# A PEER layer's turn from its up half to its down half: one-hots end five groups earlier, V's ring and the last four groups are reordered

## The chip, the core and the metric

The kernel is one Bass program on one core of a Trainium2 chip. The metric is the device time of one execution in microseconds (us), shown as the median of three runs. PE is TensorE (PEld its weight loads), DVE VectorE, ACT ScalarE, POOL GpSimd and SP SyncE, which here only issues DMAs.

## The reference, cut to what matters

One layer of an encoder runs over 576 tokens (512 of a prompt, 64 of a sample): an input projection with differential attention and a gated recurrence, cross-attention, and at the end PEER, a layer of 16384 experts that are single neurons. Only PEER and the final norm stand near the change:

```python
q = (xt @ w_pq).reshape(PEER_BLOCK, PK_HEADS, 2, PK_DHALF)
s1 = einsum('thd,hnd->thn', q[:, :, 0], k1)           # 8 heads, 128 keys each half
s2 = einsum('thd,hnd->thn', q[:, :, 1], k2)
t1, i1 = top_k(s1, 16); t2, i2 = top_k(s2, 16)
cand = (t1[..., :, None] + t2[..., None, :]).reshape(..., 256)
ts, ci = top_k(cand, 16)
e = take(i1, ci // 16) * 128 + take(i2, ci % 16)      # 8 x 16 experts of a token
g = softmax(ts)
act = gelu(einsum('td,thkd->thk', xt, u_tab[e]))
x = x + einsum('thk,thkd->td', g * act, v_tab[e])
y = rmsnorm(x, g_final)
```

## The kernel before

**Two ways to compute PEER.** The 576 tokens are five tiles: 0 to 2 (`DENSE`, 384 tokens together) are computed densely against all 16384 experts, tiles 3 and 4 by gathering the rows of U and V that a token chose.

**The up half (dense).** `up(n)` runs for 128 groups of 128 experts. SP loads a group of U (`uraw`, ring of 4), ACT takes its high part (`high`, L1440), POOL the low part (`low`, L507), and PE multiplies 24 times 128x384 (L935, three products of high and low parts for each of 8 pieces). ACT applies gelu (`gelu`, L1455) and stores the group to `ge_scratch` in HBM. Each group has two halves; place h = 2n is the middle of group n and h = 2n+1 its end.

**The gates (one-hots).** For 48 blocks of 8 tokens DVE makes two sets of one-hot rows: three operations (L2110, L2112, L2114). PE turns them by 16 matmuls of 128x128 into a dense table of gates (`c_tokens`, L959, at the place `hot_place(g)` among the halves of the up groups), ACT copies that (`copy_gates`, L1481) into `cst[0]` or `cst[1]`, four blocks to each by turns, and stores each filled one (`c_scratch`, 2 MB). `HOT_AT` and `HOT_TO` are the up groups between which the 48 blocks are spread: 54 to 127, so block 47 stands at h = 250, the middle of group 125.

**The gathered steps.** Steps 0 to 63 are tile 4's, 64 to 191 tile 3's. Of each, POOL gathers 128 rows of U and of V (L516, L524; rings of 4); DVE takes the dot products (`dot`, L1948); ACT makes the coefficient (`coefficient`, two tiny activations, L1489 and L1495); DVE adds the weighted V rows (`accumulate`, L1957, two steps later: `LAG`). Steps 0 to 63 run during the up half: behind block g DVE makes the steps that `hot_of_step` gives it, 64 steps over 48 blocks. Tile 4's sum lies in the same PSUM banks that the down half of tile 2 uses, so PE waits for ACT's copy of it (`yg4_copied`) there. Of step s, POOL's gather of U waits for dot s-4 and its gather of V for accumulate s-4; both stand in one queue with `low`.

**The down half (dense).** `down(q)` runs for 128 groups: 3 tiles x 2 halves of 128x512 (L983; each is two passes in the trace, so 12 records), over `gf`, which DVE makes as gelu times gates (`weigh`, L2126), and `vraw`, V's ring of 4 groups, which SP loads. SP reloads V and `ge` (both rings of 4) when PE is done with a group (`d_done`), and the gates `cg` (one load for 4 groups). DVE does per group a `weigh`, a dot and an accumulate of tile 3.

**The places in SBUF.** `vraw` lies in the same bytes as `cst[1]`, and `gf` and the fourth `cg` slot in those of `cst[0]`. The first three slots of `cg` lie where the one-hots were.

**The turn.** SP's queue has, behind the last load of U: wait for both stores of `cst`, `load_c(0)`, and then for q = 0 to 3 a wait for `ge`'s store, `load_ge(q)` and `load_v(q)`. DVE has: the last block, its step, two accumulates, `weigh(0)`. ACT has the coefficients of the last block behind `gelu(127)`.

**The end.** DVE adds the five tiles to the residual in the order `LAST` = 3, 4, 0, 1, 2 and normalises each with ACT's help: of tiles 0 and 1 it waits for `folded`, which PE counts inside the last group, of tile 2 for that group's end.

Of the kernel before, what the change touches and what calls it, by code (L numbers as in the profile page):

```python
# [39 lines left out]
PK_HEADS, NKEYS, TOPK = 8, 128, 16  # L40
# [21 lines left out]
DENSE = 3  # L62
# [9 lines left out]

PICKS_AT, GATES_AT, EXP4_AT, EXPD_AT, TURN_AT, EXP3_AT, HOT_AT, HOT_TO = 5, 16, 5, 42, 48, 56, 54, 127
EARLY_STEPS = STEPS4
LAG = 2


# [4 lines left out]
def hot_place(g):  # L82

    return 2 * HOT_AT + g * 2 * (HOT_TO - HOT_AT) // HOTS


def hot_of_step(s):

    return s * HOTS // EARLY_STEPS

# [82 lines left out]
def encoder_layer(nc: bass.Bass, block, a: dict, o: dict):  # L173
# [38 lines left out]
    at = 0  # L212
# [78 lines left out]
    def rank_work(r, name, heads):  # L291
# [52 lines left out]
    cst = [nc.alloc_sbuf_tensor_at(f"cst{s}", [P, NKEYS, TB], F32, offset=at + half_slots)  # L344
           for s, at in enumerate((wL_at, wH_at))]
    r = Region(wL_at + half_slots)
# [84 lines left out]
    def _(sp):  # L431
# [26 lines left out]

        for s in range(2):
            sp.wait_ge(c_store[s], 16 * TBN // 2)  # L460
        load_c(0)
        for q in range(V_RING):
            sp.wait_ge(ge_store[q], 16 * NKEYS // GE_RING)
            load_ge(q)
            load_v(q)
        load_c(1)
# [100 lines left out]
    def _(pe):  # L567
# [406 lines left out]

        def down(q):

            pe.wait_ge(gf_ready, q + 1)
            pe.wait_ge(v_in[q % V_RING], 16 * (q // V_RING + 1))
            for i in range(DENSE):
                if q == 0 and i == DENSE - 1:  # L980
                    pe.wait_ge(yg4_copied, 1)
                for half in range(2):
                    mm = pe.matmul(bank(2 * i + half), gf[:, q % GF_RING, i * P:(i + 1) * P],  # L983
                                   vraw[:, q % V_RING, half * CHUNK:(half + 1) * CHUNK],
                                   start=q == 0, stop=q == NKEYS - 1)
                if q == NKEYS - 1 and i < DENSE - 1:
                    mm.then_inc(folded, 1)
            mm.then_inc(d_done, 1)

# [9 lines left out]
        pe.wait_ge(c_copied, 2 * HOTS)  # L999
        for q in range(NKEYS):  # L1000
            down(q)
            if q == NKEYS // 2:
                fold_tile4()


    @block.scalar
    def _(act):
# [490 lines left out]
        for n in range(NKEYS):  # L1498
            if n + 3 < NKEYS:
                high(n + 3)  # L1500
            for h in (2 * n, 2 * n + 1):
                for g in range(HOTS):
                    if hot_place(g) == h:
                        for s in range(EARLY_STEPS):
                            if hot_of_step(s) == g - 1:
                                coefficient(s)
                        copy_gates(g)
                if h % 2 == 0:
                    gelu(n)
            if n == EXP4_AT:  # L1510
                exps(1, chosen[0:NS_TOK, DENSE, 2, :])
            if n == EXPD_AT:
                exps(1 + DENSE, chosen[:, 0:DENSE, 2, :])
            if n == TURN_AT:
                copy_choices()
            if n == EXP3_AT:
                exps(2 + DENSE, chosen[:, DENSE, 2, :])
        for s in range(EARLY_STEPS):
            if hot_of_step(s) == HOTS - 1:
                coefficient(s)  # L1520
# [22 lines left out]
    def _(ve):  # L1543
# [585 lines left out]


        while steps[0] < EARLY_STEPS + LAG:
            accumulate(steps[0] - LAG)
            steps[0] += 1
# [15 lines left out]
        def add_residual(j):  # L2149
# [4 lines left out]
            elif i == 4:  # L2154
                ve.wait_ge(folded, 1)
                part = ps[0:rows, 6 * BANK:8 * BANK]
            elif i < DENSE - 1:
                ve.wait_ge(folded, i + 2)
            else:
                ve.wait_ge(d_done, NKEYS)  # L2160
            if i < DENSE:
# [109 lines left out]
```

## Time and profile before

| | us |
|---|---|
| median of 3 runs | 2374.68 |
| lowest, highest | 2371.73, 2375.72 |
| span of the profiled execution | 2375.5 |
| PE, DVE busy in it | 2215.0, 1555.8 |
| up half with one-hots (first block's matmuls to the last's) | 1274.7 to 1670.2 |
| rest of the up half | 1670.2 to 1682.7 |
| PE idle between the halves | 1682.7 to 1692.2 |
| down half | 1692.2 to 2362.9 |

The profile is of one execution; its own time is not listed apart from its span, which lies at the upper end of the three runs. The page's lists of busy time say which engine works, its chain of waits which work ended last at each moment; for a change in three places the stretches around them have to be read one by one.

### The profile page before, as it was taken

The page shows a single profiled execution, that of the slowest core. Times are in us where ns is not written, and L with a number is a line of the kernel's source. Part 1 is how long each engine was busy: PE and PEld are TensorE (multiplying, and loading weights), DVE is VectorE, ACT ScalarE, POOL GpSimd, SP SyncE. Part 2 cuts the span into 40 slices and gives each one's busy share as a digit, 9 for nine tenths or more (in the row PEclk, how much of TensorE's full clock was granted, in tenths as well). Part 3 has the DMA queues.
Part 4 walks back from the last instruction along what each step waited for, and adds up shares of the span by engine and source line. Part 5 has one row for each costly group of instructions (what it writes and reads, how often), then busy time and mean ns, then how long its engine had stood idle before and what let it go on. Part 6 is the DMA issues. An engine that isn't in the chain of part 4 may idle for free.

```text
span 2375.5 us, 29974 instructions
## 1 busy us (share of the span) xinstructions
PE 2215.0 (93%) x10877; PEld 1711.6 (72%) x10877; DVE 1555.8 (65%) x2963; ACT 710.3 (30%) x1574; POOL 1154.6 (49%) x744
## 2 busy tenths in 40 slices
PE   6999999966799999989998999999899999999997
PEld 5899977744468878989998999999544444444443
DVE  3276663478732322999999999999445655455556
ACT  2244431067622312233344444444100111010101
POOL 8755454420014424246555777777444454454442
PEclk9999999967789999999999999999999999999999
DMA  6322324210223213156555999999999999999996
GB/s 240 137 102 100 113 94 140 82 62 27 71 78 149 72 36 121 59 173 196 172 173 188 369 369 355 358 355 351 332 383 378 376 386 378 365 377 384 380 379 267
DMA packets 220355, 541.97 MB, mean 228 GB/s; under 512 B 20288, under 2 KB 119424, under 8 KB 211264
## 3 DMA queue, kind: packets, MB, share of 16 engines
q1 hardware_dynamic: 113680, 245.66, 30.5%
q0 software_dynamic: 55424, 201.42, 22.2%
q10 hardware_dynamic: 51120, 93.16, 10.8%
q8 instruction: 80, 1.31, 0.2%
q14 instruction: 51, 0.42, 0.0%
HBM read 472.18 MB, written 67.67 MB: 227 GB/s over the span
## 4 chain that ended last, share of the span: by engine, by line
PE 52%; DVE 33%; issue 5%; DMA 5%; ACT 3%; POOL 1%; SPq 1%; ACTq 0%; DVEq 0%; POOLq 0%
PE ps L983 24%; PE ps L607 18%; DVE ring_u L1948 6%; PE ps L725 5%; DMA ge<-ge_scratch 3%; DVE ps L1957 3%; DVE hot L2112 2%; DVE hot L2110 2%; PE ps L586 2%; DVE pickp L2029 1%; POOL wL L501 1%; DVE pickf L2034 1%; DVE ssb L1933 1%; DVE chosen L2039 1%; DMA raw<-wts 1%
## 5 line engine op out<-in xcount | busy, mean ns | idle before, releaser
L983 PE MATMUL ps<-vraw,gf 128*128 128x512 f32 x1536 | 663.7, 594 | 14.7 <-DMA vraw<-wv 9.5
L983 PEld LDWEIGHTS ps<-vraw,gf 128*128 128x128 f32 x1536 | 292.1, 191 | 385.7 <-issue 371.0
L516 POOL DMA_INDIRECT ring_u<-u_rows,place_of x192 | 239.1, 1245 | 406.3 <-DVE ring_u L1948 387.7
L497 POOL TENSOR_SCALAR wH<-raw 128x1024 fp32r<-128x1024 f32 x112 | 122.7, 1114 | 573.5 <-PE ps L607 419.0
L507 POOL TENSOR_TENSOR uL<-uraw,uH 128x1024 fp32r<-128x1024 f32 x128 | 307.9, 2417 | 132.3 <-ACT uH L1440 131.4
L935 PE MATMUL ps<-actH,uH 128*128 128x384 f32 x1024 | 348.0, 340 | 8.2 <-POOL uL L507 7.5
L935 PE MATMUL ps<-actL,uH 128*128 128x384 f32 x1024 | 343.5, 335 | 0.0
L935 PE MATMUL ps<-actH,uL 128*128 128x384 f32 x1024 | 343.5, 335 | 0.0
L1948 DVE SCALAR_TENSOR_TENSOR ring_u<-ring_u,xn 128x1024 f32<-128x1024 f32 x192 | 312.8, 1630 | 0.0
L607 PE MATMUL ps<-actH,wH 128*128 128x288 f32 (+1 forms) x960 | 288.3, 300 | 9.7 <-DVE actL L1592 9.7
L607 PE MATMUL ps<-actH,wL 128*128 128x288 f32 (+1 forms) x960 | 285.9, 298 | 0.0
L607 PE MATMUL ps<-actL,wH 128*128 128x288 f32 (+1 forms) x960 | 285.8, 298 | 0.0
L501 POOL TENSOR_TENSOR wL<-raw,wH 128x1024 fp32r<-128x1024 f32 x112 | 284.8, 2565 | 0.0
L2126 DVE TENSOR_TENSOR gf<-ge,cg 128x384 f32<-128x384 f32 x128 | 71.9, 562 | 302.4 <-DMA ge<-ge_scratch 302.2
L524 POOL DMA_INDIRECT ring_v<-v_rows,place_of x192 | 200.5, 1044 | 73.0 <-issue 45.6
L1489 ACT ACTIVATE acted<-dots 128x1 f32<-128x1 f32 x192 | 38.3, 199 | 608.8 <-DVE ring_u L1948 598.7
L935 PEld LDWEIGHTS ps<-actH,uH 128*128 128x128 f32 x1024 | 193.5, 189 | 8.7 <-issue 7.8
L935 PEld LDWEIGHTS ps<-actL,uH 128*128 128x128 f32 x1024 | 193.5, 189 | 0.0
L935 PEld LDWEIGHTS ps<-actH,uL 128*128 128x128 f32 x1024 | 193.1, 189 | 0.0
L607 PEld LDWEIGHTS ps<-actH,wH 128*128 128x128 f32 x960 | 184.4, 192 | 10.9 <-DVE actL L1592 10.5
L607 PEld LDWEIGHTS ps<-actL,wH 128*128 128x128 f32 x960 | 184.5, 192 | 0.3
L607 PEld LDWEIGHTS ps<-actH,wL 128*128 128x128 f32 x960 | 184.2, 192 | 0.0
(300 smaller groups left out, 3345.6 us busy)
## 6 DMA issues: line engine op xcount, KB each, us to landing
uraw<-wu SPq DMA_DIRECT2D x128, 512.0 KB, 4.6
vraw<-wv SPq DMA_DIRECT2D x128, 512.0 KB, 7.6
raw<-wts SPq DMA_DIRECT2D x56, 1024.0 KB, 4.9
ge_scratch<-ge ACTq DMA_DIRECT2D x128, 192.0 KB, 4.5
c_scratch<-cst ACTq DMA_DIRECT2D x12, 2048.0 KB, 10.3
cg<-c_scratch SPq DMA_DIRECT2D x32, 768.0 KB, 13.0
ge<-ge_scratch SPq DMA_DIRECT2D x128, 192.0 KB, 8.6
xres<-x ACTq DMA_DIRECT2D x2, 2048.0 KB, 12.1
```

The lines of the kernel that those rows point to most:

```text
L497: pool.tensor_scalar(hi[:, cut], w[:, cut], 1.0, 1.0, ALU.mult, ALU.mult).then_inc(high_done, 1)
L501: pool.tensor_tensor(lo[:, cut], w[:, cut], hi[:, cut].bitcast(F32), ALU.subtract)\
L507: pool.tensor_tensor(uL[:, u].rearrange("p k n -> p (k n)"), uraw[:, u, :], uH[:, u].rearrange("p k n -> p (k n)").bitcast(F32), ALU.subtr ...
L516: pool.indirect_dma_start(out=ring_u[:, s % RING, :], out_offset=None, in_=a["u_rows"], in_offset=bass.IndirectOffsetOnAxis(ap=place_of[:, ...
L524: pool.indirect_dma_start(out=ring_v[:, s % RING, :], out_offset=None, in_=a["v_rows"], in_offset=bass.IndirectOffsetOnAxis(ap=place_of[:, ...
L607: mm = pe.matmul(cols(b), lhs, rhs, start=k == 0 and t == 0, stop=k == KT - 1 and t == 2)
L725: mm = pe.matmul(cols(b), lhs, rhs, start=k == 0 and t == 0, stop=k == KT - 1 and t == 2)
L935: mm = pe.matmul(bank(b, TD), lhs, rhs, start=k == 0 and w == 0, stop=k == KT - 1 and w == 2)
L983: mm = pe.matmul(bank(2 * i + half), gf[:, q % GF_RING, i * P:(i + 1) * P], vraw[:, q % V_RING, half * CHUNK:(half + 1) * CHUNK], start=q ...
L1948: ve.scalar_tensor_tensor(row, row, 1.0, xn[:, x_at, :], ALU.mult, ALU.mult, accum_out=dots[:, s:s + 1])\
L1957: ve.scalar_tensor_tensor(y, ring_v[:, s % RING, :], coef[:, s:s + 1], y, ALU.mult, ALU.add)\
L2126: ve.tensor_tensor(gf[:, q % GF_RING, :].rearrange("p (b t) -> p b t", t=TB), ge[:, q % GE_RING, :].rearrange("p (b t) -> p b t", t=TB), c ...
```

## The change

`HOT_TO` goes from 127 to 122: the 48 blocks are spread over 136 halves instead of 146, and block 47 stands at h = 241, the end of group 120. `hot_of_step` now spreads the 64 steps over 53 places, 48 blocks and 5 behind them (`LATE`). DVE therefore does step 57 behind block 47 and steps 58 to 63 after its last block (in the new loop ahead of the two accumulates); ACT's coefficients of steps 57 to 61 stand at places between groups 122 and 126, those of 62 and 63 behind `gelu(127)`; POOL's last gathers stand between `low(124)` and `low(127)`.

`cst[0]` and `cst[1]` change places, so V's ring now lies under `cst[0]`, whose last store is that of blocks 40 to 43. SP asks for V's four groups after that store alone, ahead of `load_c(0)`, which still waits for the other.

In the down half groups 0 to 123 go as before. The last four go tile by tile: tile 0 of groups 124 to 127, then tile 1, then tile 2, each counted in `folded` at its end; they no longer count in `d_done`.

```diff
-PICKS_AT, GATES_AT, EXP4_AT, EXPD_AT, TURN_AT, EXP3_AT, HOT_AT, HOT_TO = 5, 16, 5, 42, 48, 56, 54, 127
+PICKS_AT, GATES_AT, EXP4_AT, EXPD_AT, TURN_AT, EXP3_AT, HOT_AT, HOT_TO = 5, 16, 5, 42, 48, 56, 54, 122
+LATE = 5
+LAST_GROUPS = 4
 def hot_place(g):
-    return 2 * HOT_AT + g * 2 * (HOT_TO - HOT_AT) // HOTS
+    return min(2 * HOT_AT + g * 2 * (HOT_TO - HOT_AT) // HOTS, 2 * NKEYS - 1)
 def hot_of_step(s):
-    return s * HOTS // EARLY_STEPS
+    return s * (HOTS + LATE) // EARLY_STEPS
...
-           for s, at in enumerate((wL_at, wH_at))]
+           for s, at in enumerate((wH_at, wL_at))]
...
-        for s in range(2):
-            sp.wait_ge(c_store[s], 16 * TBN // 2)
+        sp.wait_ge(c_store[0], 16 * TBN // 2)
+        for q in range(V_RING):
+            load_v(q)
+        sp.wait_ge(c_store[1], 16 * TBN // 2)
         load_c(0)
-        for q in range(V_RING):
+        for q in range(GE_RING):
             sp.wait_ge(ge_store[q], 16 * NKEYS // GE_RING)
             load_ge(q)
-            load_v(q)
         load_c(1)
...
-        for q in range(NKEYS):
-            down(q)
+        for q in range(NKEYS - LAST_GROUPS):
+            arrived(q)
+            down(q, range(DENSE)).then_inc(d_done, 1)
             if q == NKEYS // 2:
                 fold_tile4()
+        for i in range(DENSE):
+            for q in range(NKEYS - LAST_GROUPS, NKEYS):
+                if i == 0:
+                    arrived(q)
+                mm = down(q, [i])
+            mm.then_inc(folded, 1)
...
+        while steps[0] < EARLY_STEPS:
+            gathered()
         while steps[0] < EARLY_STEPS + LAG:
             accumulate(steps[0] - LAG)
...
-            elif i < DENSE - 1:
+            else:
                 ve.wait_ge(folded, i + 2)
-            else:
-                ve.wait_ge(d_done, NKEYS)
```

`arrived(q)` holds the two waits of a group, for `gf` and for V, that stood at the head of `down(q)`.

DVE's queue before, from block 46 to the first two products of the down half (hot is a one-hot set, ps PSUM with tile 4's sum):

```order
L2114 TENSOR_TENSOR hot_119<-hot_119,ps 128x1024
L1948 SCALAR_TENSOR_TENSOR ring_u,dots<-ring_u,xn 128x1024
L1957 SCALAR_TENSOR_TENSOR ps<-ring_v,coef,ps 128x1024
L2110 TENSOR_TENSOR hot_118<-ps,chosenT 128x1024
L2112 TENSOR_TENSOR hot_119<-ps,chosenT 128x1024
L2114 TENSOR_TENSOR hot_119<-hot_119,ps 128x1024
L1948 SCALAR_TENSOR_TENSOR ring_u,dots<-ring_u,xn 128x1024
L1957 SCALAR_TENSOR_TENSOR ps<-ring_v,coef,ps 128x1024 x3
L2126 TENSOR_TENSOR gf<-ge,cg_120 128x384
```

And now, from block 47's last operation to the same product:

```order
L2127 TENSOR_TENSOR hot_119<-hot_119,ps 128x1024
L1961 SCALAR_TENSOR_TENSOR ring_u,dots<-ring_u,xn 128x1024
L1970 SCALAR_TENSOR_TENSOR ps<-ring_v,coef,ps 128x1024
L1961 SCALAR_TENSOR_TENSOR ring_u,dots<-ring_u,xn 128x1024
L1970 SCALAR_TENSOR_TENSOR ps<-ring_v,coef,ps 128x1024
L1961 SCALAR_TENSOR_TENSOR ring_u,dots<-ring_u,xn 128x1024
L1970 SCALAR_TENSOR_TENSOR ps<-ring_v,coef,ps 128x1024 x3
L2139 TENSOR_TENSOR gf<-ge,cg_120 128x384
```

Seven pairs of dot and accumulate (three of them shown) now follow the last block, where one followed it; in both queues three accumulates stand in a row ahead of the first product.

SP's queue before, behind the last load of U:

```order
L446 DMA uraw<-wu 128x1024 x128
L449 DMA cg_120<-c_scratch 128x12x128
L453 DMA ge<-ge_scratch 128x384
L456 DMA vraw<-wv 128x1024
L453 DMA ge<-ge_scratch 128x384
```

And now:

```order
L449 DMA uraw<-wu 128x1024 x128
L459 DMA vraw<-wv 128x1024 x4
L452 DMA cg_120<-c_scratch 128x12x128
L456 DMA ge<-ge_scratch 128x384 x4
L452 DMA cg_121<-c_scratch 128x12x128
```

All four groups of V stand ahead of the gates and of gelu's groups, where each stood behind one of gelu's.

ACT's queue before, from `gelu(127)` to the copy of tile 4's sum:

```order
L1455 ACTIVATE ge<-ps 128x384
L1457 DMA ge_scratch<-ge 128x384
L1489 ACTIVATE acted<-dots 128x1
L1495 ACTIVATE coef<-acted,gates_of 128x1
L1522 ACTIVATE yg<-ps 128x1024
```

And now:

```order
L1467 ACTIVATE ge<-ps 128x384
L1469 DMA ge_scratch<-ge 128x384
L1501 ACTIVATE acted<-dots 128x1
L1507 ACTIVATE coef<-acted,gates_of 128x1
L1501 ACTIVATE acted<-dots 128x1
L1507 ACTIVATE coef<-acted,gates_of 128x1
L1535 ACTIVATE yg<-ps 128x1024
```

Behind the last gelu there are now the coefficients of two steps, 62 and 63, instead of one, 63's.

## Rows read from the trace of the kernel before

**Rows 1.** The page's first lines: span, busy us by engine

```profile
span 2375.5 us, 29974 instructions
PE 2215.0 (93%) x10877; PEld 1711.6 (72%) x10877; DVE 1555.8 (65%) x2963; ACT 710.3 (30%) x1574; POOL 1154.6 (49%) x744
```

**Rows 2.** Stretches: length, busy PE PEld DVE ACT POOL, PEclk, DMA share, GB/s

```profile
737.80:744.60 6.80, 4.77 (x20) 4.77 (x21) 1.98 (x5) 0.13 (x1) 6.80 (x5) 0.50 0.90 299
1274.70:1670.20 395.50, 386.47 (x2456) 381.55 (x2456) 389.04 (x332) 190.10 (x364) 285.17 (x193) 0.99 0.93 343
1686.70:1697.00 10.30, 4.80 (x6) 2.18 (x7) 6.00 (x10) 1.49 (x6) 3.53 (x3) 0.50 1.07 375
1692.20:2342.10 649.90, 644.71 (x1493) 283.62 (x1494) 355.37 (x497) 62.20 (x250) 309.90 (x249) 1.00 1.03 379
```

**Rows 3.** Waits, 1271 to 1671: us in total, times, longest us

```profile
PE ps L959 <- DVE hot L2114: 14.9, 15, 5.9
```

**Rows 4.** Chain of work that ended last, at the turn: start us, us, what

```profile
1670.29 2.01 PE ps L959 x16
...
1672.94 10.65 DMA c_scratch<-cst
...
1685.29 6.77 DMA vraw<-wv
```

**Rows 5.** Timeline at the turn: start us, us, what [idle before <-releaser]

```profile
1671.23 2.72 DVE L1957 SCALAR_TENSOR_TENSOR ps<-ring_v,coef,ps 128x1024 f32<-128x1024 f32 x2
...
1678.57 0.49 ACT L1455 ACTIVATE ge<-ps 128x384 f32<-128x384 f32 x1 [3.67 <-PE ps L935]
...
1682.73 0.49 ACT L1455 ACTIVATE ge<-ps 128x384 f32<-128x384 f32 x1 [3.67 <-PE ps L935]
...
1684.19 1.29 DVE L1957 SCALAR_TENSOR_TENSOR ps<-ring_v,coef,ps 128x1024 f32<-128x1024 f32 x1 [10.24 <-ACT coef L1495]
1690.80 0.56 DVE L2126 TENSOR_TENSOR gf<-ge,cg 128x384 f32<-128x384 f32 x1 [5.33 <-DMA ge<-ge_scratch]
```

**Rows 6.** The last 55 us: a piece of the chain, then PE's and DVE's timelines

```profile
2337.51 10.00 DMA ge<-ge_scratch
...
2321.38 41.47 PE L983 MATMUL ps<-vraw,gf 128*128 128x512 f32 x96 [0.43 <-DVE gf L2126]
...
2350.37 0.56 DVE L2126 TENSOR_TENSOR gf<-ge,cg 128x384 f32<-128x384 f32 x1
...
2367.65 1.21 DVE L2163 TENSOR_TENSOR x2b<-x2b,ps 128x1024 f32<-128x1024 f32 x1
```

**Rows 7.** Timeline of DVE and POOL in order of time, blocks 45 to 47

```profile
1641.69 1.21 DVE L2110 TENSOR_TENSOR hot<-ps,chosenT 128x1024 f32<-128x1024 f32 x1
...
1645.20 1.32 DVE L1948 SCALAR_TENSOR_TENSOR ring_u<-ring_u,xn 128x1024 f32<-128x1024 f32 x1
...
1646.46 1.28 DVE L1957 SCALAR_TENSOR_TENSOR ps<-ring_v,coef,ps 128x1024 f32<-128x1024 f32 x1
1647.65 1.21 DVE L2110 TENSOR_TENSOR hot<-ps,chosenT 128x1024 f32<-128x1024 f32 x1
...
1649.02 4.76 POOL L507 TENSOR_TENSOR uL<-uraw,uH 128x1024 fp32r<-128x1024 f32 x2
...
1651.16 3.71 DVE L1948 SCALAR_TENSOR_TENSOR ring_u<-ring_u,xn 128x1024 f32<-128x1024 f32 x1
```

**Rows 8.** DVE's groups, 1274.7 to 1670.1: count, busy us, mean ns, idle before

```profile
L1948 DVE SCALAR_TENSOR_TENSOR ring_u<-ring_u,xn 128x1024 f32<-128x1024 f32 x64 | 157.1, 2456 | 0.0
L1957 DVE SCALAR_TENSOR_TENSOR ps<-ring_v,coef,ps 128x1024 f32<-128x1024 f32 x61 | 78.0, 1278 | 4.6 <-ACT coef L1495 4.6
```

**Rows 9.** Landing times of V, 1900 to 1990; of ge, 2325 to 2345

```profile
DMA to landing us min/median/max: 4.0/7.4/12.6
DMA to landing us min/median/max: 7.7/10.4/11.2
```

**Rows 10.** PE's timeline ahead of the stretch at 737.80

```profile
736.78 0.71 PE L648 MATMUL ps<-ident,xn 64*128 64x64 f32 x8 [2.61 <-DVE xn L1875]
739.83 0.61 PE L607 MATMUL ps<-actH,wH 128*128 128x288 f32 x1 [2.35 <-DVE actL L1592]
```

More of the change, by code:

```diff
@@ L973, in _, with down @@
             up(n, gates_behind)
[L975 to L979, printed above, removed]
+        def down(q, tiles):
+            for i in tiles:
                 if q == 0 and i == DENSE - 1:
@@ L985, in down, with arrived @@
                                    start=q == 0, stop=q == NKEYS - 1)
-                if q == NKEYS - 1 and i < DENSE - 1:
-                    mm.then_inc(folded, 1)
-            mm.then_inc(d_done, 1)
+            return mm
+        def arrived(q):
+            pe.wait_ge(gf_ready, q + 1)
+            pe.wait_ge(v_in[q % V_RING], 16 * (q // V_RING + 1))
         def fold_tile4():
@@ L1501, in _ @@
             for h in (2 * n, 2 * n + 1):
-                for g in range(HOTS):
+                for g in range(HOTS + LATE):
                     if hot_place(g) == h:
@@ L1506, in _ @@
                                 coefficient(s)
-                        copy_gates(g)
+                        if g < HOTS:
+                            copy_gates(g)
                 if h % 2 == 0:
@@ L1518, in _ @@
         for s in range(EARLY_STEPS):
-            if hot_of_step(s) == HOTS - 1:
+            if hot_of_step(s) == HOTS + LATE - 1:
                 coefficient(s)
```

## The prediction

> **What bounds the kernel now.** I read the page's busy line first: PE works 2215.0 us of a span of 2375.5 [rows 1]. An average hides stages, so next come stretches. In the down half PE is busy 644.71 us of 649.9, at a clock of 1.00 (2.4 GHz): it is the bound there [rows 2]. In the stretch with one-hots PE has 386.47 us of 395.5 and DVE 389.04, and PE's idle 9.0 us are waits: of 14.9 us behind DVE's last one-hot operation, 5.9 fall ahead of the first block, and the other 9.0 are inside [rows 2, 3]. DVE is therefore the bound there, by a little. Third, the chain of waits at the turn: block 47's matmuls at 1670.29, the store of `cst` from 1672.94 for 10.65, then V's load at 1685.29 for 6.77, to 1692.06 [rows 4]. PE starts at 1692.20, the next stretch [rows 2]. The up half ends just ahead of the last gelu, at 1682.7 [rows 5], so PE stands still for 9.5 us. Last, the end: the chain leaves PE at ge's load of 2337.51 and runs over DVE and ACT; PE ends at 2321.38 + 41.47 = 2362.85, DVE adds tile 2 only at 2367.65 [rows 6]. PE has 4.8 us to spare there.
>
> **The up half.** Nothing is removed: 48 blocks, 128 groups and 64 steps stay. DVE does 57 dots and 55 accumulates ahead of block 47, where it did 63 and 61, and the rest behind it. Its operations: a block is 1651.16 - 1647.65 = 3.51 us from its first operation to the next dot; an accumulate is followed after 1647.65 - 1646.46 = 1.19; a dot takes 1.26 where nothing holds it (1645.20 to 1646.46) and much more beside POOL's `low` (3.71 beside two of them, 4.76 together) [rows 7]. The mean of 64 is 2.456 [rows 8]; less an overlap of 0.07, as between 1.32 and 1.26, I take 2.39. Before: 47 x 3.51 + 63 x 2.39 + 61 x 1.19 = 388.2. The stretch took 395.5; 4.6 of the difference is DVE's wait for the first coefficients [rows 8], and 2.7 I keep as an unexplained remainder. After: 165.0 + 57 x 2.39 + 55 x 1.19 + 4.6 + 2.7 = 374.0. Block 47 starts at 1274.7 + 374.0 = 1648.7, 21.5 earlier. Behind it stand 14 halves instead of 5, and a half is (1682.73 - 1678.57) / 2 = 2.08 [rows 5], so 9 x 2.08 = 18.7 are given back. **Gain 2.8.** The bound above is PE alone: its idle 9.0 all gone. The bound below comes from the dots: a block is now 7.77 us of DVE's work where it was 8.2, and if dots met `low` oftener, by a tenth of the 1.2 us that they lose now, 57 x 0.12 = 6.8 would turn 2.8 into -4.0. I take 2.8, since DVE's own rows give it.
>
> What moves behind block 47 (seven dots, nine accumulates, at most 7 x 2.39 + 9 x 1.19 = 27 us) has 14 halves, 29 us of PE's work, above it, but each step also waits for its gather. POOL's last gathers of V now stand ahead of `low(125)` to `low(127)` and wait for accumulates, which wait for coefficients behind a gelu. From the lengths above I estimate that `low` still comes some 5 us ahead of PE: priced at nothing, and if that cover goes PE waits a few us (a rival below).
>
> **The turn.** The last store of `cst` is issued 2.7 us behind block 47's matmuls [rows 4], so at 1651.4, and lands near 1662. V waits only for the store of four blocks earlier, so it is asked for when U's last load is out, long ahead of the end. V's landing and the gates are off the path. What is late next is DVE: `accumulate(63)` needs the coefficient behind `gelu(127)`. It started at 1684.19, 1.5 us behind the up half's end of 1682.7, after DVE had idled 10.24 for it [rows 5]. Now steps 62 and 63 both wait for that place: two accumulates take 2.72, `weigh(0)` 0.56 [rows 5], so PE starts 1.5 + 2.7 + 0.56 = 4.75 behind the end, where it was 9.5. **Gain 4.75.** The rest of SP's queue hides under this: `ge(0)` waits for the store of group 124, 12.5 us ahead of the end; by the slowest rows, a store like the 10.65 of `cst` and a load of 11.2 [rows 4, 9], it lands some 5 us later than DVE needs it, by a load like the 6.77 about a microsecond. Ends 4.75 and about 0; I take 4.75, since the big store that stood beside ge's is now gone.
>
> The clock: from 1686.7, 4.0 us into the idle time, to 1697.0 the granted clock was 0.50 (1.2 GHz) [rows 2]. 4.80 us of PE's work lay in it, 2.4 of which full speed would save. An idle time of 4.75 is only a little over those 4.0, so I let it fall again, difference 0; it may not fall (+2.4).
>
> **Early groups of the down half.** V's four groups land at once instead of one after another, `ge` the same way. Its idle time is 649.9 - 644.71 = 5.2 over 124 groups [rows 2], so no more than about 3 can come or go here; 0.
>
> **The end.** The last four groups are 649.9 / 124 = 5.2 each, a tile a third, 1.72. In the old order `gf(127)` is wanted 15 us behind the end T of group 123 (2342.1), in the new one at T + 5.2. It was made at 2350.37 + 0.56 = T + 8.8 [rows 6], and can't come sooner, since ge's slot is free at T. PE waits 3.7 in all, first for `gf(126)`, which hangs on the load that ended at 2347.5, then for 127. Against this: DVE reads tiles 0 and 1 when it gets to them, and does not wait for PE; so earlier tiles gain nothing, and 3.7 goes into the 4.8 to spare. What is left over is the clock. Around 737.8 PE was held by two short waits as well, 2.61 and 2.35, and from there the clock was 0.50 for 6.8 us, with 4.77 of work, 2.4 lost [rows 2, 10]. 3.7 + 2.4 is 1.3 over 4.8; with the wait's own latency **a loss of 1.5**. Ends: 0 (no fall) and -3.
>
> **The sum.** 2.8 + 4.75 + 0 - 1.5 = 6.05. Span 2375.5 - 6.05 = 2369.5. The median of the runs is 0.8 under this span, so 2368.6.
>
> **Rivals.**
>
> *Transfers bound the down half.* Its DMA share is 1.03 and it moves 379 GB/s [rows 2]; if the queues were the limit, a sooner start would only mean longer waits, and what the turn gains would be lost by group 127. Price: 4.75 and perhaps part of 2.8 go, 2373 to 2376. Against it: V, asked for when its slot is free, lands in 4.0 to 12.6 us, median 7.4 [rows 9]; a saturated queue would not return to 4.0 and would not leave PE 99% busy. The Trainium skill ("HBM Reference", section "Specifications (TRN2)") puts a core's share at about 358 GB/s and what a core alone reaches at about 425. By the first, the 246 MB of this stretch (379 x 649.9) would need an estimated 688 us, which is more than the 649.9 measured; the trace disagrees with it here and lies under the second, by which nothing is lost.
>
> *Dots meet POOL more: slower.* Place: DVE's dots between blocks 0 and 47. Free they take 1.26, in the mean 2.39, so 1.13 is lost to POOL. Each 0.1 us more on 57 dots is 5.7 us of the path. At 0.11 more the whole gain is gone; at 0.19 the kernel is slower by 0.2%; at 0.21, a dot in 18 beside two more lows (3.71), it is 6.05 - 12 = -6, 2380. For it: blocks stand 2.83 halves apart instead of 3.04, so the pattern of dots against lows shifts, and it was regular. Against: as many lows fall on a microsecond as before, and DVE's own work is the slower clock of both patterns. The Trainium skill ("SBUF — State Buffer", section "SBUF: two separate sides") tells of a port pair that an operation of DVE with two inputs in SBUF or one of GpSimd takes for its whole length, while the other fully blocks. The rows fit: a dot of 3.71 beside two lows. By that rule alone a dot could wait for a whole low each time.
>
> *PE sets the pace.* With PE's matmuls for a block (2.0) and 2.83 halves, a block is 7.9 us of PE's work against 7.77 of DVE's; if DVE's waits hide in it, PE's idle 9.0 goes entirely: 6.2 more than forecast, 2362.4; with a clock that stays up at the turn, 2360.
>
> *The edit does less than it says.* POOL's gathers hold `low(126)` or `low(127)`, or `ge(0)` is last at the turn: 4.75 lost, 2373.4.
>
> **How the numbers follow.** Forecast, 2364 to 2372: 0.55 (0.48 of it faster). Transfers: 0.17, no change. Dots: 0.10, slower in 0.08. PE's pace: 0.13, faster. Less than it says: 0.05, no change but for 0.01. 0.2%, about what a measurement of this kernel can tell from no change, is 4.75 us: faster is under 2369.9, slower over 2379.4. So faster 0.61, same 0.30, slower 0.09. The likeliest case gives 2368.6. The range takes in PE's pace below, at 2361, and the transfers above, at 2375.5; outside stay most of the slow case and the clock's last gain.
>
> **What would show it.** The last block's matmuls start near 1649, and PE's waits for one-hots there are under 9 us; the mean dot is within 0.1 of 2.46. PE starts the down half 4 to 6 us behind the up half's end, released by `gf` with accumulates ahead of it on DVE, and no V load ends last there. V's median landing stays near 7.4 and the 124 groups near 650. PE waits some 3.7 us inside the last four groups, and the adds at the end are still in DVE's row. Wrong makes it: a down half that grows by what the turn gave, dots over 2.6, an idle turn of 8 or more, or a wait of DVE for PE's last tile.

## The result, and the profile after

The changed kernel takes 2359.76 us (median of 6 runs, 2354.17 to 2365.82) against 2373.52 of the kernel before in the same sessions: ratio 0.9945, 95% interval 0.9931 to 0.996. Faster was forecast, but by 6 us, not by 13 to 14: the time lies below the stated range of 2361 to 2375.5. A profile is of one execution, and the work ahead of the one-hots alone varied: the first block's products started anywhere between 1266.2 and 1274.7 in the profiles of this study, nearly all of them of kernels that are the same up to there. So stretches are compared below, not spans.

The page of the changed kernel, first lines (the counterpart of [rows 1]):

```profile
span 2359.8 us, 29973 instructions
PE 2209.1 (94%) x10877; PEld 1710.2 (72%) x10877; DVE 1541.6 (65%) x2963; ACT 708.7 (30%) x1574; POOL 1157.0 (49%) x744
```

Its stretches, columns as in [rows 2]: block 0 to block 47, PE's pause, and the down half up to about group 123:

```profile
1273.80:1637.20 363.40, 363.36 (x2348) 363.36 (x2349) 350.23 (x316) 178.94 (x341) 266.80 (x179) 0.99 0.96 356
1668.30:1679.30 11.00, 0.01 (x1) 0.00 (x0) 3.21 (x4) 2.40 (x6) 0.94 (x1) 0.67 1.04 389
...
1679.33:2329.20 649.87, 645.10 (x1495) 283.80 (x1496) 357.89 (x501) 62.24 (x251) 308.38 (x249) 1.00 1.02 378
```

In the first stretch PE is busy all the time and DVE no longer is: the bound has changed hands. The waits from 1271 to 1671 (counterpart of [rows 3]) and DVE's groups in the first stretch (counterpart of [rows 8]) say the same:

```profile
PE ps L963 <- DVE hot L2127: 5.9, 1, 5.9
```

```profile
L1961 DVE SCALAR_TENSOR_TENSOR ring_u<-ring_u,xn 128x1024 f32<-128x1024 f32 x58 | 122.6, 2116 | 0.0
L1970 DVE SCALAR_TENSOR_TENSOR ps<-ring_v,coef,ps 128x1024 f32<-128x1024 f32 x56 | 71.7, 1281 | 11.3 <-ACT coef L1507 11.3
```

PE waits for a one-hot once, ahead of the first block, where it waited 15 times; DVE waits 11.3 us for coefficients, and a dot takes 2.12 us where it took 2.46.

The turn, from the chain of waits (counterpart of [rows 4]; start us, us, what), then from the timeline (counterpart of [rows 5]):

```profile
1639.19 29.13 PE ps L939 x168
1668.31 11.02 issue
```

```profile
1664.21 11.40 SPq L456 DMA_DIRECT2D ge<-ge_scratch  x4
...
1669.81 2.71 DVE L1970 SCALAR_TENSOR_TENSOR ps<-ring_v,coef,ps 128x1024 f32<-128x1024 f32 x2 [4.07 <-ACT coef L1507]
...
1678.67 0.56 DVE L2139 TENSOR_TENSOR gf<-ge,cg 128x384 f32<-128x384 f32 x1 [6.15 <-DMA ge<-ge_scratch]
```

The accumulates start 1.5 us behind the up half's end and take 2.71, as forecast; but then DVE waits 6.15 us for `ge(0)`. The sum of the transfers between 1639.9 and 1678.7, with the issues by line (KB each, median us to landing), shows why:

```profile
DMA packets 6664, 15.41 MB, mean 397 GB/s; under 512 B 526, under 2 KB 4119, under 8 KB 6534
...
vraw<-wv SPq DMA_DIRECT2D x4, 512.0 KB, 12.0
cg<-c_scratch SPq DMA_DIRECT2D x2, 768.0 KB, 17.6
...
ring_v<-v_rows,place_of POOLq DMA_INDIRECT x7, 10.5
ring_u<-u_rows,place_of POOLq DMA_INDIRECT x6, 8.9
```

15.4 MB in 38.8 us, with no gap: above all the last store of gates, V's four groups, the first load of gates, and 13 gathers of 0.5 MB, of which the last six are tile 3's. Among them `ge(0)` needed 14.4 us where it had needed 6.7.

`ge(0)` was not late alone. `weigh(0)` also needs the first load of gates, which SP now asks for behind V's four groups. The 17.6 above is a median over two such loads; the sum of 1639.9 to 1664.2, with the first alone, has

```profile
cg<-c_scratch SPq DMA_DIRECT2D x1, 768.0 KB, 28.4
```

It was asked for at 1649.73 and landed near 1678.1, half a microsecond ahead of `ge(0)`; in the kernel before it had needed 6.6 us. The profile puts a wait down to what came last; a sooner `ge(0)` alone would have gained about that half microsecond.

By stretches, from the two profiled executions:

| | before | after | gained |
|---|---|---|---|
| up to block 0 | 1274.7 | 1273.8 | 0.9 |
| block 0 to the up half's end | 408.0 | 394.5 | 13.5 |
| PE's pause | 9.5 | 11.0 | -1.5 |
| PE's first product to the request for V of group 127 | 650.1 | 649.0 | 1.1 |
| from there to the end | 33.3 | 31.5 | 1.8 |

The last two rows are not told apart from chance: in a second profile of the changed kernel (whole_again, below) they are 646.3 and 35.6. The 13.5 is: that profile has 393.3 for the same stretch.

### The profile page after: what moved, and what is told of

It is laid out like the page before. It is cut to its first block, busy times and chain, and to the rows that moved or that the text cites. A ratio compares the mean times of both kernels' runs of the same rounds, so it can differ in the third digit from the quotient of the medians.

```text
span 2359.8 us, 29973 instructions
## 1 busy us (share of the span) xinstructions
PE 2209.1 (94%) x10877; PEld 1710.2 (72%) x10877; DVE 1541.6 (65%) x2963; ACT 708.7 (30%) x1574; POOL 1157.0 (49%) x744
## 4 chain that ended last, share of the span: by engine, by line
PE 67%; DVE 20%; DMA 4%; issue 3%; ACT 3%; POOL 1%; SPq 0%; ACTq 0%; DVEq 0%; POOLq 0%
PE ps L985 23%; PE ps L611 18%; PE ps L939 13%; PE ps L729 5%; DMA ge<-ge_scratch 4%; PE ps L963 4%; PE ps L590 2%; DVE pickp L2042 1%; POOL wL L505 1%; DVE pickf L2047 1%; DVE ssb L1946 1%; DVE chosen L2052 1%; PE ps L808 1%; ACT prob L1250 1%; DVE topif L1943 1%
## 5 line engine op out<-in xcount | busy, mean ns | idle before, releaser
L520 POOL DMA_INDIRECT ring_u<-u_rows,place_of x192 | 233.9, 1218 | 389.9 <-DVE ring_u L1961 367.3
L1961 DVE SCALAR_TENSOR_TENSOR ring_u<-ring_u,xn 128x1024 f32<-128x1024 f32 x192 | 294.6, 1535 | 0.0
L528 POOL DMA_INDIRECT ring_v<-v_rows,place_of x192 | 206.9, 1077 | 70.7 <-issue 48.4
L611 PEld LDWEIGHTS ps<-actH,wH 128*128 128x128 f32 x960 | 183.9, 192 | 10.9 <-DVE actL L1605 10.5
```

Of the source, the lines that this page charges most:

```text
L520: pool.indirect_dma_start(out=ring_u[:, s % RING, :], out_offset=None, in_=a["u_rows"], in_offset=bass.IndirectOffsetOnAxis(ap=place_of[:, ...
L528: pool.indirect_dma_start(out=ring_v[:, s % RING, :], out_offset=None, in_=a["v_rows"], in_offset=bass.IndirectOffsetOnAxis(ap=place_of[:, ...
L611: mm = pe.matmul(cols(b), lhs, rhs, start=k == 0 and t == 0, stop=k == KT - 1 and t == 2)
L1961: ve.scalar_tensor_tensor(row, row, 1.0, xn[:, x_at, :], ALU.mult, ALU.mult, accum_out=dots[:, s:s + 1])\
```

## The experiments

"Up half" runs from block 0's matmuls to the up half's end. "Pause" is PE's idle time between the halves. "Products" is the count of PE's records in the first 160 us of the down half, from the rows of stretches; at 12 for each 5.15 us there is room for 373, and each one missing is 0.43 us of standing (the clock's share among it). The kernel before and tail_only are the same up to the last four groups and have 359 and 364: about 2 us of standing lie within what two executions of one kernel differ by.

| kernel | block 0 to 47 | up half | pause | products | ratio to before |
|---|---|---|---|---|---|
| before | 395.5 | 408.0 | 9.5 | 359 | 1 |
| whole change | 363.4 | 394.5 | 11.0 | 364 | 0.9945 |
| whole_again | 362.2 | 393.3 | 11.1 | 363 | 0.9939 (0.9922 to 0.9956) |
| hots_only | 363.8 | 394.8 | 4.8 | 354 | 0.9935 (0.992 to 0.9949) |
| hots_again | 363.3 | 394.3 | 4.8 | 355 | 0.9938 (0.9919 to 0.9958) |
| v_only | 394.2 | 406.7 | 9.6 | 364 | 0.9989 (0.9974 to 1.0004) |
| tail_only | 395.4 | 407.9 | 10.4 | 364 | 1.0003 (0.999 to 1.0015) |
| no_tail | 363.6 | 394.7 | 10.5 | 363 | 0.9953 (0.9939 to 0.9967) |
| late0 | 386.4 | 417.6 | 3.3 | 362 | 1.001 (0.9993 to 1.0028) |
| to127 | 382.1 | 394.4 | 21.0 | 364 | 0.9985 (0.9971 to 0.9999) |
| late_alone | 382.0 | 394.4 | 21.7 | 359 | 1.0001 (0.9989 to 1.0013) |
| hold_v64 | 363.4 | 394.4 | 6.0 | 356 | 0.9957 (0.9941 to 0.9972) |
| all_early | 354.2 | 401.7 | 0 | 342 | 0.9965 (0.9947 to 0.9983) |
| no_rows | 363.4 | 394.4 | 4.8 | 366 | 0.9903 (0.9883 to 0.9922) |
| early_no_rows | 355.1 | 402.6 | 0 | 371 | 0.9923 (0.9899 to 0.9947) |
| lean | 362.2 | 393.3 | 4.8 | 358 | 0.996 (0.9939 to 0.9982) |
| early_lean | 355.0 | 402.8 | 0 | 356 | 0.9994 (0.998 to 1.0008) |
| hots_to120 | 361.1 | 400.5 | 3.3 | 356 | 0.9948 (0.9929 to 0.9968) |

### Each part alone

**hots_only**: of the change only

```diff
-... HOT_AT, HOT_TO = ... 54, 127
+... HOT_AT, HOT_TO = ... 54, 122
+LATE = 5
```

with what belongs to it (the spread of the steps, the places of the coefficients, the loop behind the last block).

> The kernel before with the one-hots ended at group 122 and five steps behind them (HOT_TO, LATE) and nothing else: V's ring, SP's order and the last groups are as before. Theory 'PE sets the pace': block 47 at about 1637 and the up half's end near 1668, 14 us earlier, as with the whole change, no wait of PE for a one-hot after the first block. Theory 'transfers bound the turn': in the changed kernel 15.4 MB went by in the 38.8 us before the first product, and V's 2 MB were among them ahead of ge(0); with V asked for behind each ge here, ge(0) should land earlier and PE start 7 us or less behind the up half's end (11.0 with the whole change): span near 2357. Rival 'V asked for early is what the turn needs': V lands last again, PE starts 9.5 us or more behind the end, span 2361 or more.

Measured 2357.39 against 2373.41, no slower than the whole change. Chain of waits at the turn:

```profile
1639.87 29.13 PE ps L938 x168
1669.00 4.76 issue
1673.76 13.51 PE ps L984 x24
1687.35 10.05 DMA ge<-ge_scratch
```

The pause of 4.76 is the forecast's own 4.75, but with V asked for as before: `ge(0)`, asked for at 1662.36, landed in 4.1 us, and the first load of gates, now ahead of V's groups, in 11.7 (transfers from 1650.9 to 1651.3):

```profile
cg<-c_scratch SPq DMA_DIRECT2D x1, 768.0 KB, 11.7
```

PE then stands early in the down half, behind a load of `ge`: 354 products in 160 us, 10 fewer than in the whole change. Of the 6.2 us that the shorter pause gave, the first groups took 4.3 back.

**v_only** (`vraw` and the buffers of gates change places, V's loads ahead of the gates; `HOT_TO` 127, all steps at the blocks, the end as before):

> The kernel before with V's ring under the other buffer of gates and V asked for ahead of the gates, and nothing else. Block 47 stays at 1670, so the last store of gates (1672.9 to 1683.6) still stands ahead of load_c(0) and ge(0). Theory 'transfers bound the turn': the gates and ge(0) land at about 1690.5 as before, only V's own 1.3 us beyond them go: gain 0 to 1.5 us, 2373. Rival 'V is the last thing at the turn, and what its row says is what goes': 4 us or more, under 2370.

Measured 0.9989, no change that can be told, and the pause is 9.60. V no longer ends last, `ge(0)` does; timeline:

```profile
1687.62 0.56 DVE L2139 TENSOR_TENSOR gf<-ge,cg 128x384 f32<-128x384 f32 x1 [6.15 <-DMA ge<-ge_scratch]
```

**tail_only** (the last four groups tile by tile, nothing else) and **no_tail** (the whole change with `LAST_GROUPS = 1`):

> The kernel before with the last four groups tile by tile and nothing else. Theory 'PE's waits there lie in its spare time': PE waits 1.5 to 4 us in the last four groups, DVE's adds come no sooner and no later: within 1 us of before, 2374. Rival 'the tile order gave the 2.8 us that the end got shorter': 2371. Rival of the prediction: clock falls, 1.5 us slower, 2376.

> The whole change but for the last groups, of which only the last one goes tile by tile (its order of products is then that of before). Theory 'waits in spare time': same as the whole change within 1 us, 2360, ratio to before 0.9945. Rival 'the tile order gave the end's 2.8 us': 2362.5.

Measured 1.0003 and 0.9953: no difference that can be told, though intervals of some 3 us to either side don't exclude the 1.5 of the forecast. The waits are there, in tail_only's timeline, and the last add starts 0.95 us behind PE's end at 2348.27 + 15.72:

```profile
2343.91 1.98 PE L984 MATMUL ps<-vraw,gf 128*128 128x512 f32 x4 [1.98 <-DVE gf L2138]
...
2348.27 15.72 PE L984 MATMUL ps<-vraw,gf 128*128 128x512 f32 x36 [2.38 <-DVE gf L2138]
...
2364.94 1.21 DVE L2175 TENSOR_TENSOR x2b<-x2b,ps 128x1024 f32<-128x1024 f32 x1
```

**whole_again** and **hots_again**, the whole change and its first part on one chip:

> The whole change once more, beside the one-hots' part alone on the same chip. Theory 'V asked early and the tile order bring nothing beside the one-hots' part': 2358 to 2360, and the ratio within 0.1% of hots_again's. Rival 'V asked early costs part of the turn (pause 11.0 against 4.76)': 2 to 4 us above hots_again.

> The one-hots' part alone once more (HOT_TO and LATE; V's ring, SP's order and the end as before). Either theory: pause 4.8 us and 8 us of standing in the first 30 groups, 2357 to 2358, ratio 0.9935; the question is the distance to whole_again.

2356.45 and 2355.04, ratios 0.9939 (0.9922 to 0.9956) and 0.9938 (0.9919 to 0.9958); the pauses are 11.1 and 4.8 again. So the two other parts bring nothing that can be told beside the first, and cost nothing that shows in the time. What V asked for early does to the turn shows between no_tail and hots_only, which differ in V's part alone: the first load of gates takes 27.2 us instead of 11.7, `ge(0)` 14.1 instead of 4.1, and the pause is 10.5 instead of 4.8.

### What frees PE in the up half

**late0**: the whole change with `LATE = 0`, all 64 steps at the 48 blocks.

> The whole change, but with all 64 steps behind the 48 blocks as before (LATE = 0): a block has 1.33 steps instead of 1.21. Theory 'DVE's work for a block decides, and a dot costs what POOL lets it': 3.51 + 1.33 x (2.39 + 1.19) = 8.3 us for a block against PE's 7.73, PE waits again at many blocks, block 47 at about 1663 and the up half's end near 1694, 12 us later than before the change: 2385. Rival 'a block's shorter spacing alone makes dots cheap': dots stay near 2.1, 7.8 us for a block, few waits, up half's end near 1673, 2362.

PE waits again (the waits, then DVE's groups in 1270.6 to 1656.9):

```profile
PE ps L963 <- DVE hot L2127: 22.5, 12, 5.9
```

```profile
L1961 DVE SCALAR_TENSOR_TENSOR ring_u<-ring_u,xn 128x1024 f32<-128x1024 f32 x64 | 144.9, 2266 | 0.0
```

A block takes 386.4 / 47 = 8.22 us, near the 8.3 of the first theory, and the up half ends at 1688.1. But the kernel isn't 12 us slower: the pause is 3.3, since the first gates and `ge(0)` have landed by 1684.2, ahead of the up half's end. Both numbers for the total were wrong; the mechanism of the up half is the first theory's, with a mean dot of 2.27, not the 2.39 that it took.

**to127** (the whole change) and **late_alone** (its first part): steps spread, `HOT_TO` back at 127.

> The whole change, but with the one-hots ended at group 127 as before and only the steps spread over 53 places: 1.2 steps for a block, block 47 at the place where it stood before. Theory 'the steps taken from the blocks are what frees PE': no wait of PE for a one-hot behind the first, all 13 us of the up half, its end near 1669; the last store of gates then goes from about 1659 to 1669, gates and ge(0) land near 1677, PE starts 7 to 9 us behind the end: 2358 to 2361. Rival 'ending five groups earlier is what frees PE': waits stay, up half's end 1680 or later, 2370.

> Of the one-hots' part only the spread of the steps (LATE = 5) with HOT_TO = 127 as before; V and the end as before. The up half should end 13 us earlier, as with to127. Theory 'bytes of the last steps at the turn': tile 4's last seven steps and the first of tile 3 are gathered behind block 47, beside the store of gates, so the pause is 15 us or more (20.97 with to127) and takes the gain back: 2366 to 2370. Rival 'to127's long pause came from V being asked for early': pause under 10 us, 2360.

In both, PE waits for no one-hot behind the first and the stretch is 13.4 us shorter than before with the same places; taking steps from the blocks is what frees PE. And in both it is lost again at the turn (late_alone, chain and timeline):

```profile
1652.74 8.99 DMA c_scratch<-cst
1662.23 6.60 SPq L456
1668.88 15.17 DMA vraw<-wv
```

```profile
1684.19 2.04 PE L984 MATMUL ps<-vraw,gf 128*128 128x512 f32 x2 [21.70 <-DMA vraw<-wv]
```

The last steps' gathers now go by beside the last store, and the load of gates that follows it needs 20.1 us, `ge(0)` 20.5. With V early (to127) or not, the pause is 21 us. So ending the one-hots earlier is the other half of the gain: it brings nothing to PE in the up half, but puts store and gathers under PE's last 14 halves.

### What the turn is bound by

**hold_v64**: the whole change, with

```diff
         def gather_v(s):
+            if s == 64:
+                pool.wait_ge(gf_ready, 1)
```

> The whole change, and POOL's gather of V for step 64 (the first of tile 3), with all behind it in POOL's queue, waits for the first product gf(0). Three gathers of 0.5 MB leave the time before the first product. Theory 'transfers bound the turn': 1.5 MB at 397 GB/s are 3.8 us, the pause of PE is 7 us instead of 11; DVE then waits some 2 us for step 64's rows, which PE does not feel: 2357. Rival 'the gates' load or its small packets bound it by themselves': pause stays at 10 us or more.

With three gathers fewer ahead of the first product the pause is 6.03 instead of 11.02 (the first gates land in 22.8 us instead of 28.4, `ge(0)` in 9.9 instead of 14.4). But then there are 356 products instead of 364: 3.4 of the 5.0 us are given back, and the time is the whole change's.

**all_early**: `HOT_TO = 118`, the last coefficients at a place in group 124, V and the end as before.

> HOT_TO = 118, LATE = 5, the coefficients of steps 62 and 63 moved from behind gelu(127) to a place of their own in group 124; V's ring, SP's order and the end as in the kernel before. Theory: with V asked for behind each ge, gates and ge(0) land before the up half's end (1663 and 1666 in the run with the one-hots' part alone), and now no accumulate waits for the last gelu, so that PE passes from one half to the other with under 2 us of pause and its clock stays up: 3 to 4 us at the turn and 2.4 of clock less than that run, 2352 if the down half keeps it, 2357 if transfers give it back. Block spacing 2.67 halves asks 7.25 us of PE and about 7.5 of DVE, so some waits for one-hots come back without moving the end.

No pause at all, and the worst first groups: PE goes straight on, and stands 3.75 us for V early on (timeline):

```profile
1679.84 2.05 PE L984 MATMUL ps<-vraw,gf 128*128 128x512 f32 x2 [3.75 <-DMA vraw<-wv]
```

That is not what makes it 6 us slower than hots_only (2363.23 against 2357.39): pause and standing together are much the same, 13.3 and 12.9. Its up half is 6.9 us longer, 401.7. With the blocks this close PE waits for one-hots again, eight times and 6.3 us behind the first block: DVE sets the pace there. early_no_rows and early_lean have this longer up half too.

**no_rows** and **early_no_rows**: hots_only and all_early, with 8 rows instead of 128 gathered for steps 64 to 75, so that these steps' sums are left out of the result.

> The one-hots' part alone (as hots_only), and of steps 64 to 75, tile 3's first twelve, POOL gathers 8 rows instead of 128, so 11.8 MB of U and V are left out of the turn and the first groups (these steps' sums are then not the reference's). In hots_only PE paused 4.76 us and then stood 8.5 us in the first 30 groups, 13.2 together; in the whole change 11.0 and 4.1, 15.1 together. Theory 'the bytes of the turn and the first groups set its length, and what the pause gives back the groups take': both shrink, the pause stays at 4.7 (accumulates) and the first 30 groups stand under 4 us, of which 2.4 are the clock's: 4 to 6 us less than hots_only, 2352. Rival 'the first groups stand for the order in SP's queue, not for bytes': 8 us stay, 2357.

> all_early with the same 11.8 MB of rows left out. all_early had no pause and 13.8 us of standing in the first 30 groups. Theory 'bytes': no pause and under 5 us in the first 30 groups, 9 us less than all_early: 2353 or, against its profiled span of 2364.1, 2355. Rival 'order in SP's queue' (V(1) is asked for only behind ge(1), whose store of group 125 is the last to land): the first two groups' 6.7 us stay, 2360.

Without those bytes the standing goes too: 0.9903 and 0.9923. First 160 us of the down half of hots_only, no_rows, all_early and early_no_rows, in this order (length, busy PE with its count, and so on as above, DMA share and GB/s last):

```profile
1673.76:1833.76 160.00, 155.99 (x354) 67.93 (x355) 85.93 (x121) 15.92 (x63) 75.60 (x61) 0.98 1.04 384
```

```profile
1671.81:1831.81 160.00, 159.92 (x366) 70.47 (x367) 88.83 (x125) 16.41 (x65) 78.50 (x64) 0.98 0.95 327
```

```profile
1670.78:1830.78 160.00, 150.59 (x342) 65.36 (x342) 79.15 (x111) 15.83 (x60) 68.98 (x56) 0.98 1.03 375
```

```profile
1670.06:1830.06 160.00, 159.06 (x371) 70.36 (x371) 88.09 (x123) 17.20 (x66) 76.86 (x62) 1.00 0.98 340
```

354 and 342 products at a DMA share of 1.03 and more, 366 and 371 where there was less to move. V's order in SP's queue is unchanged here, so that order alone was not it; the rows that were left out take bytes and packets with them, and the two were not told apart. In us, pause and standing together: before 9.5 + 6.0 = 15.5; whole change 11.0 + 3.9 = 14.9; hots_only 4.8 + 8.1 = 12.9; hold_v64 6.0 + 7.3 = 13.3; all_early 0 + 13.3 = 13.3. With 11.8 MB less: 4.8 + 3.0 = 7.8, and 0 + 0.9. These five differ by 2.6 us, hardly more than chance: they pay one bill of transfers, and the edits move it between the pause and the first groups. It is not the same in every version: late0 pays 3.3 + 4.7 = 8.0, hots_to120 3.3 + 7.3 = 10.6, and to127, whose last store comes late against the up half's end, 21.0 + 3.9 = 24.9. So it is not the bytes alone, but also when they go by.

**lean** and **early_lean**: nothing left out, but 3.5 MB of gates and of tile 3's rows asked for later.

```diff
-        load_c(1)
...
+            if q % EG == 2 and q // EG + 2 < GROUPS:
+                load_c(q // EG + 2)
...
+        def ahead(s):
+            return 2 if STEPS4 + 2 <= s < STEPS4 + 4 else 3 if STEPS4 + 4 <= s < STEPS4 + 20 else RING
```

> hots_only with 3.5 MB pushed back from the turn and nothing left out: the second to fourth loads of gates go out one behind every fourth group instead of two at once and two soon after, and POOL gathers tile 3's steps 66 to 83 two or three steps ahead of DVE instead of four. Theory 'bytes': 3.5 MB at 397 GB/s are 8.8 us of transfers; the first 30 groups stand 3 us or less beyond the clock's 2.4 instead of 8.5 and the gain stays to the end: 2352 to 2354. Rival 'what is pushed back must be fetched later at a rate with no room': the standing moves to later groups, 2357.

> all_early with the same 3.5 MB pushed back. Theory 'bytes': no pause, and the 13.8 us in the first 30 groups fall by up to 8.8: 2355. Rival 'no room later': 2363 as all_early.

lean's pause and standing come to 11.2, but the time is 0.996, no better, and early_lean is 0.9994. PE now stands elsewhere, in lean's profile near the end, where a product waits for `ge` (timelines of PE and DVE):

```profile
2301.35 17.41 PE L987 MATMUL ps<-vraw,gf 128*128 128x512 f32 x36 [2.27 <-DVE gf L2141]
...
2321.72 1.98 PE L987 MATMUL ps<-vraw,gf 128*128 128x512 f32 x3 [2.96 <-DVE gf L2141]
```

```profile
2321.11 0.56 DVE L2141 TENSOR_TENSOR gf<-ge,cg 128x384 f32<-128x384 f32 x1 [8.80 <-DMA ge<-ge_scratch]
```

Two things were changed at once, and whether the later gates or the shorter lead of the gathers does this was not tried.

**hots_to120**: hots_only with `HOT_TO = 120`.

> hots_only with HOT_TO = 120: block 47 four halves earlier, a block in 7.4 us of PE against 7.4 of DVE. Theory 'the pause and the first groups share one bill of bytes': the up half ends as in hots_only, pause 4.8, standing in the first 30 groups 6 to 9, 2357, no different from hots_only. Rival 'an earlier last store frees the turn': standing under 5, 2354.

0.9948 (0.9929 to 0.9968), no gain: pause 3.3 and standing 7.3, some 2 us less than in hots_only, but the up half takes 400.5 instead of 394.8, with six waits of PE for one-hots behind the first block (4.0 us of idle). It did not end as in hots_only, as was expected. No version tried that computes everything is told apart from the whole change as the faster one; hots_only does as well with fewer edits.

## Why the prediction was wrong, point by point

**The up half: 2.8 forecast, 13.5 measured.** This is the step that failed: it took DVE for the bound behind the edit as well, and PE was. The stretch to block 47 was forecast at 374.0 and measured 363.4, with PE busy for 363.36 of it. Two things in the forecast's sum for DVE were wrong. DVE's waiting of 4.6 and the remainder of 2.7 were carried over as if they were work; as soon as DVE is not the bound, its waits (11.3 us here) lie beside PE's work. And a dot was held at 2.39, where the mean fell to 2.12, 2.05 by the same deduction of 0.07: the sum without waits is 165.0 + 57 x 2.05 + 55 x 1.19 = 347, not 366.7. That 366.7 is near the measured 363.4 is luck; the 363.4 is PE's. The mean dot moved with the pattern (2.12 in the whole change, 2.27 in late0, 2.28 in to127, against 2.46); why, was not tried.

The rival "PE sets the pace" had the mechanism but not the size, and that its 2360 lies near the measured 2359.76 is luck: it counts on a turn 4.75 shorter and a clock that stays up there, and neither came. It priced PE's waits at their 9.0 us of idle. Two blocks of the kernel before, PE's timeline, one without a wait and one with:

```profile
1359.00 0.33 PE L935 MATMUL ps<-actH,uL 128*128 128x384 f32 x1
...
1359.17 1.95 PE L959 MATMUL ps<-hot,hot 128*128 128x128 f32 x16
...
1360.87 0.42 PE L935 MATMUL ps<-actH,uH 128*128 128x384 f32 x1
```

```profile
1368.31 2.05 PE L959 MATMUL ps<-hot,hot 128*128 128x128 f32 x16 [0.95 <-DVE hot L2114]
...
1370.12 0.42 PE L935 MATMUL ps<-actH,uH 128*128 128x384 f32 x1
```

Unhindered, a block holds up the stream of products by 1360.87 - 1359.00 - 0.17 = 1.70 us. The block that waited has 0.95 of idle, but it also lost the overlap with the product before it (0.16) and took 1.81 instead of 1.70 from its first product to the next group's: 0.95 + 0.27 = 1.22 more. Fourteen such blocks lost 9.0 + 14 x 0.27 = 12.8 us, which is nearly all of the 13.5.

**The turn: 4.75 forecast, -1.5 measured.** The chain on DVE was right to a tenth (1.5 and 2.71), and hots_only paused for the 4.76 that it gives. The step that failed is "V's landing and the gates are off the path" and, with it, "the rest of SP's queue hides under this": bounds of 4.75 and about 0 were given for `ge(0)`, by single rows of transfers, and none for the gates. Measured, the first gates took 28.4 us and `ge(0)` 14.4, and they landed half a microsecond apart; the result lies beyond the lower bound. What went unasked was the sum: seven steps' and tile 3's gathers, V and the store all moved into the same 39 us, 15.4 MB at a rate of 397 GB/s and a DMA share of 1.03, which left no room. The early request for V helped V, which was then not late, and held back the gates and `ge(0)` behind it in SP's queue, which were. In the six profiles in which both were late, `ge(0)` landed 0.4 to 1.0 us behind the gates; whether it had to wait for them was not tried.

**Transfers.** The rival "transfers bound the down half" was put down with V's 4.0 us landings. It was largely right on what a sooner start is worth and too wide in its place: the steady groups are hardly bound (PE is busy for 467.15 of the 470 us from 1850 to 2320), but the first 30 or so are, and there most of a shorter pause comes back as standing (hots_only, hold_v64). hots_only paused for 4.7 us less than the kernel before and stood for 8.1, where that kernel stood for 6.0 and tail_only, the same up to there, for 3.9: some 2 to 4 us of the 4.75 forecast at the turn were lost again by group 30. The Trainium skill ("HBM Reference", section "Specifications (TRN2)") puts a core's share at about 358 GB/s and what a core alone reaches at about 425. The transfers at the turn ran at 397 GB/s, again over the first and under the second.

**Early groups: 0 to 3 forecast.** "No more than about 3 can come or go" was drawn from a kernel whose pause had paid the bill already; all_early stood for 13.3.

**The end: -1.5 forecast, nothing measured.** PE's waits came (1.98 and 2.38 in tail_only, 4.4 against 3.7), but the clock did not fall, so they fit into the 4.8 to spare; the 0.2 that the forecast added for the wait's own latency stands on no row. PE's last four groups in tail_only (columns as in [rows 2]):

```profile
2343.00:2364.00 21.00, 17.70 (x40) 7.43 (x40) 16.65 (x23) 6.72 (x15) 0.05 (x1) 1.00 0.32 118
```

A clock of 1.00 throughout. Two waits of 2.61 and 2.35 had stood beside a fall earlier in the program [rows 10]; these two, in a stretch that was otherwise busy, did not bring one. In the profile of the whole change the waits were only 0.70 and 0.83. The 1.8 us that the end was shorter there go with one load of `ge` (8.24 us for 10.00), not with the edit: in whole_again, the same kernel, the end took 35.6.

**The clock at the turn** fell again in both, 0 difference as taken; with all_early's passage without a pause it did not fall there but at 1678.5, in the wait for V; in early_no_rows, without either wait, it stayed at 1.00 through the first 160 us.

**Dots meeting POOL more** (the slower case) did not come: the mean dot fell. Nor did POOL's late gathers hold `low`: PE's 14 halves behind block 47 took 29.13 us, which is 14 x 2.08.

## What to carry to other kernels

When two engines take turns as the bound, price a lighter load by each engine's work alone, take the larger, and leave out the idle time of the one that was the bound: here it did not travel, and neither did the mean of an operation beside another engine. A short wait of PE costs more than its idle row. Where a change moves transfers together, sum the bytes of the stretch and divide by the rate that the trace reaches there before pricing any single load, and price every load that the next product needs, not only the one that ended last before; and if the stretch behind it also runs at a DMA share of 1, expect much of a shorter pause to be paid back in the next groups.

## What the runs showed of the hardware

One load can take four times as long for what stands beside and ahead of it: the first load of gates (768 KB in pieces of 512 bytes) landed in 6.6 us at the turn of the kernel before, in 11.7 in hots_only, in 20.1 in late_alone and in 28.4 in the whole change, behind V's groups. A gather asked for beside it in late_alone (rows of 4 KB) took 8.2. That the size of the pieces is a cause was not tried by itself.

A wait of PE for a one-hot cost 0.27 us beyond the idle time that the profile shows, in 14 places alike.
